# x in 256-column pieces, small loads between the chunks, and the last output tile stored by row block from SyncE's queue

**Trace summary.** The page is one execution under the profiler, slowest core; times in us unless marked ns, Lnnn a source line. Parts: engine busy times, 40 slices in busy tenths (PEclk is TensorE's granted clock), DMA queues, the critical chain, the costliest instruction groups (busy, mean ns, idle before and its releaser), DMA issues.

```text
span 2364.5 us, 30185 instructions
## 1 busy us (share of the span) xinstructions
PE 2343.2 (99%) x10706; PEld 1946.4 (82%) x10706; DVE 1405.2 (59%) x1562; ACT 1071.0 (45%) x1242; POOL 158.8 (7%) x188
## 2 busy tenths in 40 slices
PE   8999999999999999999999999999999999999999
PEld 6788878888888888888888888888888888888887
DVE  4668555566666676444465555555666666665443
ACT  5444554544444444444444456445444444444332
POOL 2224210000000000000011110001000000000000
PEclk9999999999999999999999999999999999999999
DMA  6455456566666665555667665655666666656664
GB/s 205 137 169 161 142 156 192 187 194 195 190 193 191 197 191 192 192 190 189 181 181 194 173 211 152 169 175 184 193 194 192 193 192 193 192 192 203 203 199 137
DMA packets 228196, 435.57 MB, mean 184 GB/s; under 512 B 17444, under 2 KB 17544, under 8 KB 227992
## 3 DMA queue, kind: packets, MB, share of 16 engines
q1 hardware_dynamic: 223040, 429.97, 58.9%
q0 software_dynamic: 752, 4.21, 0.5%
q10 hardware_dynamic: 4328, 0.37, 0.1%
HBM read 432.38 MB, written 2.11 MB: 184 GB/s over the span
## 4 chain that ended last, share of the span: by engine, by line
PE 98%; DVE 1%; ACT 0%; DMA 0%; issue 0%; POOL 0%; DVEq 0%; ACTq 0%
PE acc L336 31%; PE acc L338 31%; PE acc L337 31%; PE tp L306 1%; PE wk L438 1%; DVE w_lo L894 1%; PE wk L490 0%; PE tp L500 0%; DMA xres<-in_x_dram 0%; PE wk L412 0%; PE wk L349 0%; PE wk L350 0%; PE wk L348 0%; PE wk L516 0%; PE wk L517 0%; PE wk L518 0%
## 5 line engine op out<-in xcount | busy, mean ns | idle before, releaser
L894 DVE TENSOR_TENSOR w_lo<-raw,w_hi 128x1024 fp32r<-128x1024 f32 x816 | 1026.8, 1268 | 756.9 <-ACT w_hi L554 756.7
L554 ACT ACTIVATE w_hi<-raw 128x1024 fp32r<-128x1024 f32 x816 | 861.2, 1060 | 1033.6 <-PE acc L338 992.8
L336 PE MATMUL acc<-w_hi,xt_hi 128*128 128x512 f32 x2304 | 904.8, 393 | 5.5 <-DVE w_lo L894 3.9
L338 PE MATMUL acc<-w_hi,xt_lo 128*128 128x512 f32 x2304 | 898.6, 390 | 0.0
L337 PE MATMUL acc<-w_lo,xt_hi 128*128 128x512 f32 x2304 | 898.2, 390 | 0.0
L336 PEld LDWEIGHTS acc<-w_hi,xt_hi 128*128 128x128 f32 x2304 | 433.3, 188 | 97.9 <-DVE w_lo L894 5.0
L338 PEld LDWEIGHTS acc<-w_hi,xt_lo 128*128 128x128 f32 x2304 | 433.1, 188 | 90.4
L337 PEld LDWEIGHTS acc<-w_lo,xt_hi 128*128 128x128 f32 x2304 | 433.4, 188 | 89.5 <-issue 1.0
L336 PE MATMUL acc<-w_hi,ht_hi 128*128 128x512 f32 x704 | 274.4, 390 | 0.0
L338 PE MATMUL acc<-w_hi,ht_lo 128*128 128x512 f32 x704 | 274.1, 389 | 0.0
L337 PE MATMUL acc<-w_lo,ht_hi 128*128 128x512 f32 x704 | 274.1, 389 | 0.0
(11 more groups left out here) (174 smaller groups left out, 906.0 us busy)
## 6 DMA issues: line engine op xcount, KB each, us to landing
raw<-in_ffn_w_gate_dram SPq DMA_DIRECT2D x176, 512.0 KB, 4.4
raw<-in_ffn_w_up_dram SPq DMA_DIRECT2D x176, 512.0 KB, 4.3
raw<-in_ffn_w_down_dram SPq DMA_DIRECT2D x176, 512.0 KB, 4.3
raw<-in_fox_w_in_dram SPq DMA_DIRECT2D x128, 512.0 KB, 5.1
raw<-in_gla_w_in_dram SPq DMA_DIRECT2D x96, 512.0 KB, 4.1
raw<-in_gla_w_o_dram SPq DMA_DIRECT2D x32, 512.0 KB, 4.4
raw<-in_fox_w_o_dram SPq DMA_DIRECT2D x32, 512.0 KB, 4.2
xres<-in_x_dram SPq DMA_DIRECT2D x4, 512.0 KB, 7.8
```

The lines of the kernel that those rows point to most:

```text
L336: pe.matmul(o, xh, wh, start=(k == 0), stop=False)
L338: last = pe.matmul(o, xl, wh, start=False, stop=(k == chunks * KC_CHUNK - 1))
L554: nc.scalar.activation(w_hi[:, slot, :], raw[:, slot, :], ACT.Copy).then_inc(hi_done, 1)
L894: nc.vector.tensor_tensor(w_lo[:, slot, :], raw[:, slot, :], w_hi[:, slot, :].bitcast(F32), ALU.subtract).then_inc(lo_done, 1)
```

**Timings so far.**

- time, median of 3 runs (lowest, highest): 2366.73 us (2366.46, 2367.95)
- span of the profiled execution: 2364.5 us
- TensorE (PE) busy: 2343.2 us, 99% of the span
- VectorE (DVE) / ScalarE (ACT) busy: 1405.2 us, 59% / 1071.0 us, 45%
- granted clock of TensorE, all slices: 9 tenths or more
- share of PE in the chain that ended last: 98%
- second wait of TensorE for a low half at the start: ends at 18.77 us
- first table load of ScalarE: at 7.62 us, 1.28 us long
- copies of 256 elements, ScalarE (L598) / VectorE (L935): 0.39 us / 0.42 us each
- ScalarE's starts of a weight chunk in steady state: 2.72 us apart
- narrow product: from 39.88 us; the second tile's first matmul is at 45.72 us
- low half of the second tile's first chunk: DVE L894, from 42.32 us, 3 copies in 3.58 us
- last matmul: starts at 2358.53 us

**Computes.**

```python
for i in range(2):
    h = rms_norm(x, norm_mix[i])
    x = x + (gla_mixer, fox_mixer)[i](h)      # first product: h @ gla_w_in
    h = rms_norm(x, norm_ffn[i])
    x = x + (silu(h @ w_gate[i]) * (h @ w_up[i])) @ w_down[i]
return x

def rms_norm(x, g):
    return x * lax.rsqrt(jnp.mean(x * x, axis=-1, keepdims=True) + 1e-6) * g
```

**Change tried.** x is loaded in eight pieces of 256 columns, in the order given by `x_before`. Each is turned by four transposes into one half of tp; the first two turns stand before the first chunk, the others before chunks 1 to 6. The small loads on ScalarE's queue, all but the first, stand after chunks 0 to 3, and a copy of two elements on ScalarE stands at the start. In the last chunk of the last tile of the second down projection the matmuls go by row block; each block is added by itself, and stored from SyncE's queue. The counts of `staged` and of the turns are renumbered to match; of that only some lines are shown.

```diff
@@ -205,7 +205,9 @@
         landed = [sem(f"chunk_landed_{s}") for s in range(SLOTS)]
         hi_done, lo_done, chunk_used = sem("hi_done"), sem("lo_done"), sem("chunk_used")
-        x_landed = [sem(f"x_landed_{t}") for t in range(DT)]
+        x_landed = [sem(f"x_landed_{h}") for h in range(CH)]
+        half_turned, half_hi, half_lo = sem("x_half_turned"), sem("x_half_hi"), sem("x_half_lo")
+        rows_summed, last_stored = sem("last_rows_summed"), sem("last_rows_stored")
         mix_rows_landed, rows_landed, small_landed = sem("norm_mix_landed"), sem("rows_landed"), sem("small_landed")
         narrow_landed = [sem("gla_narrow_landed"), sem("fox_narrow_landed")]
         ident_made, masks_made, consts_made = sem("ident_made"), sem("masks_made"), sem("consts_made")
...
@@ -274,11 +275,15 @@
                         load(w_down[layer], j % HCH * KC_CHUNK * P, i * (2 * N) + j // HCH * N,
                              Lin(c_down, 2 * HCH, i), j)
+            def load_x(h):
+                s = slice(h * KC_CHUNK * P, (h + 1) * KC_CHUNK * P)
+                sp.dma_start(xres[:, :, s], x[0, :, s].rearrange("(b p) n -> p b n", p=P)) \
+                    .then_inc(x_landed[h], 16)
+            x_before = {0: (0,), 1: (1,), 2: (2,), 3: (3,), 4: (4, 5), 5: (6,), 6: (7,)}
             for j in range(2 * CH):
-                if j < DT:
-                    sp.dma_start(xres[:, :, j * N:(j + 1) * N],
-                                 x[0, :, j * N:(j + 1) * N].rearrange("(b p) n -> p b n", p=P)) \
-                        .then_inc(x_landed[j], 16)
+                for h in x_before.get(j, ()):
+                    load_x(h)
                 load(gla_w_in[0], j % CH * KC_CHUNK * P, j // CH * N, Lin(C["gla_in"]), j)
             project(gla_w_in[0], 2 * N, 2 * QT + 2 * DT - 2, C["gla_in"] + 2 * CH)
             project(gla_w_o[0], 0, DT, C["gla_o"])
...
@@ -287,6 +292,10 @@
             project(fox_w_in[0], 3 * D + FH, DT, C["fox_in"] + 3 * DT * CH)
             project(fox_w_o[0], 0, DT, C["fox_o"])
             swiglu(1, C["ffn1"], C["down1"])
+            for b in range(TB):
+                sp.wait_ge(staged, G["ffn1"] + FT + DT + b)
+                sp.dma_start(out[0, b * P:(b + 1) * P, (DT - 1) * N:DT * N], stage[:, b, :]).then_inc(last_stored, 16)
+            sp.wait_ge(last_stored, 16 * TB)
         @block.tensor
...
@@ -295,19 +304,15 @@
                 wait(pe, tp_hi, n)
                 wait(pe, tp_lo, n)
-                src = stage[:, :, :]
-                if n.reg is None and n.base < DT:
-                    pe.wait_ge(x_landed[n.base], 16)
-                    src = xres[:, :, n.base * N:(n.base + 1) * N]
-                else:
-                    wait(pe, staged, n + (1 - DT))
+                wait(pe, staged, n + 1)
                 for kk in range(N // P):
                     for b in range(TB):
-                        last = pe.transpose(tp[:, kk, b * P:(b + 1) * P], src[:, b, kk * P:(kk + 1) * P],
+                        last = pe.transpose(tp[:, kk, b * P:(b + 1) * P], stage[:, b, kk * P:(kk + 1) * P],
                                             ident[:, :])
                 last.then_inc(turned, 1)
-            def tile(pair, c, off, hi, lo, chunks=CH, turn_n=None, mid=None, before=None, ready=None):
+            def tile(pair, c, off, hi, lo, chunks=CH, turn_n=None, mid=None, before=None, ready=None,
+                     rows_first=False):
                 for j in range(chunks):
...
@@ -326,16 +331,20 @@
                         wait(pe, tp_lo, turn_n + 1)
                     slot = (c.base + off + j) % SLOTS
                     wait(pe, lo_done, c + (off + j + 1))
-                    for r in range(KC_CHUNK):
+                    order = [(r, b) for r in range(KC_CHUNK) for b in range(TB)]
+                    if rows_first and j == chunks - 1:
+                        order = [(r, b) for b in range(TB) for r in range(KC_CHUNK)]
+                    for r, b in order:
                         k = j * KC_CHUNK + r
                         wh = w_hi[:, slot, r * N:(r + 1) * N]
                         wl = w_lo[:, slot, r * N:(r + 1) * N]
-                        for b in range(TB):
-                            o = acc[:, pair, b, :]
-                            xh, xl = hi[:, k, b * P:(b + 1) * P], lo[:, k, b * P:(b + 1) * P]
-                            pe.matmul(o, xh, wh, start=(k == 0), stop=False)
-                            pe.matmul(o, xh, wl, start=False, stop=False)
-                            last = pe.matmul(o, xl, wh, start=False, stop=(k == chunks * KC_CHUNK - 1))
+                        o = acc[:, pair, b, :]
+                        xh, xl = hi[:, k, b * P:(b + 1) * P], lo[:, k, b * P:(b + 1) * P]
+                        pe.matmul(o, xh, wh, start=(k == 0), stop=False)
+                        pe.matmul(o, xh, wl, start=False, stop=False)
+                        last = pe.matmul(o, xl, wh, start=False, stop=(k == chunks * KC_CHUNK - 1))
+                        if rows_first and j == chunks - 1 and (r, b) == (KC_CHUNK - 1, 0):
+                            last.then_inc(rows_summed, 1)
                     last.then_inc(chunk_used, 1)
             def narrow_product(hi, lo, which):
...
@@ -377,15 +386,28 @@
                 for t in range(DT):
                     tile(t % 2, Lin(c_down), t * HCH, ht_hi, ht_lo, HCH,
                          turn_n=Lin(g_down - 1 + t) if t and g_down is not None else None,
-                         ready=g_up + FT if t == 0 else None)
+                         ready=g_up + FT if t == 0 else None, rows_first=g_down is None and t == DT - 1)
+            def half_turn(h):
+                if h >= 2:
+                    pe.wait_ge(half_hi, h - 1)
+                    pe.wait_ge(half_lo, h - 1)
+                pe.wait_ge(x_landed[h], 16)
+                for kk in range(KC_CHUNK):
+                    for b in range(TB):
+                        k = KC_CHUNK * h + kk
+                        last = pe.transpose(tp[:, 2 * (h % 2) + kk, b * P:(b + 1) * P],
+                                            xres[:, b, k * P:(k + 1) * P], ident[:, :])
+                last.then_inc(half_turned, 1)
             pe.wait_ge(ident_made, 1)
-            turn(Lin(0))
             pe.wait_ge(mix_rows_landed, 16)
             pe.transpose(wk[:, 0, 0:GAIN_FFN0], grow[0:GAIN_FFN0, :], ident[0:GAIN_FFN0, 0:GAIN_FFN0]) \
                 .then_inc(rows_turned, 1)
-            turn(Lin(1))
+            half_turn(0)
+            half_turn(1)
             def first_turns(j):
...
@@ -393,11 +415,10 @@
                     pe.wait_ge(gains_ready, 1)
                     pe.wait_ge(rows_landed, 16 * ROW_LOADS)
                     pe.transpose(wk[:, 0, 0:84], grow[:, :], ident[0:84, 0:84]).then_inc(rows_turned, 1)
-                if j in (2, 4):
-                    turn(Lin(j // 2 + 1))
-                if j % 2 == 0:
-                    pe.wait_ge(tp_hi, j // 2 + 1)
-                    pe.wait_ge(tp_lo, j // 2 + 1)
+                if 1 <= j < CH - 1:
+                    half_turn(j + 1)
+                pe.wait_ge(half_hi, j + 1)
+                pe.wait_ge(half_lo, j + 1)
             levels = ["diag", "far"] + list(LEVELS)
...
@@ -462,7 +483,7 @@
             jobs[slots[first + 4]] = lambda: turn(Lin(gy + 2))
             for t in range(2 * QT + 2 * DT):
                 tile(t % 2, Lin(C["gla_in"]), t * CH, xt_hi, xt_lo,
-                     turn_n=Lin(DT - 1 + t) if 1 <= t <= 2 * QT else None, mid=jobs.get((t, 1)),
+                     turn_n=Lin(t - 1) if 1 <= t <= 2 * QT else None, mid=jobs.get((t, 1)),
                      before=first_turns if t == 0 else None)
                 if t == 0:
                     narrow_product(wn_hi, wn_lo, 0)
...
@@ -680,12 +701,38 @@
                     (BIAS_G, gla_b_g2[0].rearrange("(k p) -> k p", p=P)),
                     (GAIN_QK, fox_q_gain.to_broadcast([DT, P])), (GAIN_QK + DT, fox_k_gain.to_broadcast([DT, P]))]
             assert len(rows) == ROW_LOADS + 1
-            for r0, src in rows:
+            def load_rows(r0, src):
                 ac.dma_start(grow[r0:r0 + src.shape[0], :], src) \
                     .then_inc(rows_landed if r0 else mix_rows_landed, 16)
-            ac.dma_start(w_g2[:, :], gla_w_g2[0]).then_inc(small_landed, 16)
-            ac.dma_start(b_f[:, :], fox_b_f.rearrange("a h -> h a")).then_inc(small_landed, 16)
-            load_narrow(wn, gla_w_in[0][:, 2 * KD + 2 * D:2 * KD + 2 * D + R], 0)
+            load_rows(*rows[0])
+            ac.wait_ge(consts_made, 1)
+            nc.scalar.activation(act[:, 0, 0:2], nhalf[:, 0:2], ACT.Copy)
+            def small_loads(j):
+                if j == 0:
+                    load_rows(*rows[1])
+                    load_rows(*rows[2])
+                elif j == 1:
+                    load_rows(*rows[3])
+                    load_rows(*rows[4])
+                    load_rows(*rows[5])
+                elif j == 2:
```

(54 more changed lines are left out.)

**After the run.** About level: a run takes 0.19% less time than it did.

The changed kernel takes 2363.12 us (median of 19 runs, 2362.24 to 2364.01) against 2366.73 us (19 runs, 2366.28 to 2370.18). The medians differ by 3.6 us, 0.15%. The ratio is 0.9981 with an interval of 0.9975 to 0.9987; it shows a little more than the medians because 9 of the 19 runs of before lie at 2367.9 us or above and no run of after is spread so far. The traced run of the changed kernel took 2362.39 us, near the fastest of its 19.

The account below looks back on a forecast made before the run. The prediction took TensorE, 99% busy, to bound the kernel, so only its late start, waits in its stream and the tail count. 2366.7 - 2.7 (head) - 1.5 (tail) = 2362.5; predicted 2362.6 us, range 2360.9 to 2364.8.

Parts of the forecast that it names:

- the likeliest case: Whole kernel: a time within 0.2% of before, chance 0.63, against 0.34 for faster and 0.03 for slower.
- What bounds the head: Head: TensorE's late start and waits put into its stream; at the second tile, the row scale and low half's split.
- a loop that was to hold without a wait: Head, between chunks: turn to next chunk's low half 3.1 us, as long as a chunk (2.7) with its turn.
- An earlier first matmul, by 5 us: Start: first matmul near 9.0 us instead of 13.94, from a smaller piece, fewer transposes and copies, and the early table load.
- 0.6 us for slow first matmuls: First matmuls, 0.43 us apart and later 0.23: they cost perhaps 0.6 us more.
- 2.7 us of turns against 1.9: Between the chunks: six turns of four transposes take 2.7 us, where two of eight took 1.9.
- A gain of 3.6 to 4.4 us at the last turn: Last turn of x: what is left there of the earlier start after turns and slow first matmuls, 3.6 to 4.4 us.
- The row scale gives back 1.4 us of the head's gain: Before the second tile: split after 12.7 us, TensorE after 11.3, a new wait of 1.4 us; net head gain 2.7.
- No gap in the matmuls behind 18.77 us: Kernel before: TensorE 99% busy, its matmuls following one another without a gap from 18.77 us.
- 1.5 us at the tail: Behind the last matmul: about 0.6 of the add's 1.23 us stays, store 4.0 to perhaps 3.2, hand-over 0.25 less; gain 1.5.
- The strongest other side: Early loads: 1 KB pieces slow them, every chunk waits 1 us, head loses 7 us, time 2369.5; chance of slower 0.03.

**Why the gain was 3.6 us.**

The main cause has two halves. At the start the changed kernel gains 1.96 us, at the end 1.88 us; the spans differ by 3.84 us, and from the second output tile to the last matmul nothing moves (1.96 us ahead, then 1.92). Of the 5.45 us by which the first matmul came earlier only those 1.96 are left: 1.2 us went into slow first matmuls, 1.55 into the turns between the chunks and their waits, and 1.8 into waits ahead of the second output tile, which needs ScalarE's row scale, and this hangs on the last turn of x, now put two chunks later; 1.06 us came from an old wait that is gone. The tail is shown by a run: with it alone put back as it was, the 5.97 us behind the last matmul were back, and the kernel took 2365.4 us instead of 2363.1 (of these 2.3 us the tail is 1.88). The head is shown by the marks of the traces; by the medians it is worth 1.2 us alone, with an interval that just reaches no gain.

**The forecast** was 2362.6 us, 2.7 us from the head and 1.5 from the tail. The time, 2363.12 us, lies in its range and within 0.2% of before, the likeliest case. What bounds the head was named rightly. One step of the head was wrong (a loop that was to hold without a wait), a term was left out, and the sizes of both halves were off, in opposite directions, so that the total came so near is in part luck.

**An earlier first matmul, by 5 us.** It was 5.45 us (13.94 to 8.49). The rows give its parts: x's first piece 1.51 us (forecast 0.8), the shorter turn 0.81 (1.0), the table load 1.30 (1.3), two copies less on ScalarE 0.71 (0.8), two less on VectorE 0.72, and 0.40 behind the start of VectorE's subtraction, where the old kernel's second turn had ended last. With the table load put back behind the first turn, the first matmul came at 9.58 us, the second tile 0.68 us later, and the time was 0.85 us longer. In the old kernel an early table load alone brought the second tile forward by 0.84 us. That is 35 to 45% of what the head gained; the rest comes with the smaller pieces. The Trainium skill (ScalarE: Activation LUTs, What ACT_TABLE_LOAD costs) states about 1283 ns for the load; the trace agrees, with 1.28 us.

**0.6 us for slow first matmuls.** This term was mis-sized. The matmuls of the first chunk start 0.43 us apart instead of 0.23, in all 11 steps where five did before: 1.2 us more (the first step has 0.33 us extra, each other 0.2). With 18 spare transposes in TensorE's idle time the trace, of the slowest run, has only 3 slow steps and the second tile 1.11 us earlier, and the median was 2360.6 us. In a run with the same head and the old tail there were 8 slow steps, so this cost also changes from run to run.

**2.7 us of turns against 1.9, and a loop that just holds.** The loop did not hold. The forecast put 3.1 us from a turn to the low half of the next chunk, as long as a chunk with its turn, and no wait. In the trace it is 3.70 us (turn at 13.62, low half done at 17.32), and at every second turn TensorE waits for it:

```profile
16.09 1.23 DVE L940 TENSOR_TENSOR w_lo<-raw,w_hi 128x1024 fp32r<-128x1024 f32 x1
...
16.82 0.60 PE L401 MATMUL tp<-ident,xres 128*128 128x128 f32 x4
17.46 0.47 PE L343 MATMUL acc<-w_hi,xt_hi 128*128 128x512 f32 x1
...
20.36 0.60 PE L401 MATMUL tp<-ident,xres 128*128 128x128 f32 x4
20.71 0.48 PE L343 MATMUL acc<-w_hi,xt_hi 128*128 128x512 f32 x1
```

Behind the turns at 13.62, 20.36 and 27.00 us the next matmul starts 0.35 to 0.38 us later, behind those at 16.82, 23.56 and 30.23 us 0.60 to 0.64 us later, each time 0.14 us after the subtraction's end. The turn's own length of 0.60 us, whose end is modelled, covers this wait, so the timeline marks none. Without waits six turns would cost the stream 0.44 us each, 2.6 us, as forecast; with the waits it is 3.3 us up to the end of the last turn. The two of before cost 0.88 each (a step of 1.03 and one of 0.31 us instead of two of 0.23), 1.75 us. The term was 0.8 us in the forecast and came to 1.55.

**A gain of 3.6 to 4.4 us at the last turn.** TensorE is through it at 30.7 us (30.23 and a turn of 0.44); the same point of the stream stood at 34.4 before (28.11, a turn of 0.87, two chunks). This is 3.75 us and inside the forecast, but only since a term that it left out makes up for the two above: the old stream's wait near 18 us, 0.79 us idle and 1.06 with the matmuls' new start, is gone. 5.45 - 1.2 - 1.55 + 1.06 = 3.76. The terms that the forecast named add up to the lower end alone (5 - 0.8 - 0.6 = 3.6), and its 2.7 us for the head start from some 4.1; no term accounts for the difference.

**The row scale gives back 1.4 us of the head's gain.** This was right in kind and too small: 1.8 us are given back (3.75 less 1.96). ScalarE copies the eighth chunk only after the last turn, then squares x, and GpSimd makes the scale. From the start of the last turn to the second tile it is 13.37 to 13.39 us in all five traces that have the new start and the squares behind the eighth chunk, whenever that turn starts (29.12 to 30.91 us): what the head gains is what brings the last turn forward. That ScalarE's two marks stand where they stood before the change, 31.99 and 41.16 us against 31.98 and 41.16, is a coincidence: the last turn starts 2.12 us later and the way from it is 2.11 us shorter. TensorE had some 2 us to spare ahead of the second tile (its low half was due at 43.5 us, the matmul came at 45.56), and that spare time is used up. It now waits 0.24 us at the seventh chunk, idles 0.64 us at the eighth and 0.50 us at the ninth, and each of the two idle times costs about 0.25 us beyond it, as the old one near 18 us did (0.79 idle, 1.06 in all). With the squares placed between the chunks the second tile's high half started at 37.45 us, the wait of 0.50 us was gone, and the kernel took 2361.6 us. No run put the last turn back to an earlier chunk.

**No gap in the matmuls behind 18.77 us.** The forecast read the old kernel so. Its trace has three waits of TensorE between 107 and 121 us, 0.61, 2.51 and 1.62 us, and the changed kernel has them too (0.61, 2.49, 1.52). They cost both traces the same, but runs differ there by up to 2.8 us, and that is likely why the old kernel's times fall into two groups; no trace of its upper group was taken.

**1.5 us at the tail.** It was 1.88 us. The add shrank by 0.54 us (forecast 0.6), and from its end to the span's end it is 2.97 us instead of 4.31, so 1.34 us went where the forecast had 0.8 for the store and 0.25 for the hand-over. (Its terms add up to 1.65 us; it put 1.5.) With the same two row blocks stored from GpSimd's queue, 1.13 us came back: the queue, not the size, is most of the tail's gain. The Trainium skill (DMA: Bandwidth & Descriptors, Latency and other measured facts) puts the first byte at about 0.6 us on SyncE's path and 1 us on GpSimd's. The measured difference, 1.13 us from the add's end to the end of the program, has the same sign and is larger; the traces don't show its parts.

**The strongest other side**, 1 us of waiting in every chunk from 1 KB pieces, did not come: TensorE waited for the halves of chunks 0.43 us at the first, 0.64 at the eighth and 0.50 at the ninth, and about 0.25 at the third, the fifth and the seventh.

The sum of the forecast's errors: 0.7 us too much at the head, half of it at the last turn and half in what the row scale gives back, and 0.4 too little at the tail. What stays open is why the kernel with the squares between the chunks gains 1.5 us by the medians, where its trace shows 0.7 us behind the last turn and the second tile only 0.26 us earlier, and why the one with the spare transposes gains 2.5 us, where its trace shows 1.1.

**What to carry to other kernels.**

When a start is moved forward, look for what else the next stage waits on, and for where in the stream that begins: here the row scale hangs on the last turn of x, which the change put two chunks later, so the gain ended with what TensorE had to spare there. A timeline's idle time can miss a wait that a modelled length covers; compare the starts. A last store is worth splitting so that only its last part stands behind the last matmul, and on a queue whose store ends sooner. Judge differences of a few tenths of a per cent by marks in the timeline, stage by stage, since two medians can differ by a stretch of slow matmuls that the change did not touch.

**What the runs showed of the hardware.**

**Slow matmuls at a granted clock of 1.00.** In the windows view of the changed kernel (us; busy time and count of PE, PEld, DVE, ACT, POOL; granted clock; DMA share; GB/s) the stretch of slow matmuls at the start reads like a stretch with 0.23 us between matmuls, and a slow stretch later on does not:

```profile
8.00:12.00 4.00, 3.57 (x9) 2.81 (x9) 2.45 (x4) 1.78 (x3) 0.00 (x0) 1.00 1.07 393
...
18.00:22.00 4.00, 4.00 (x22) 3.33 (x21) 2.23 (x4) 2.25 (x5) 0.00 (x0) 1.00 0.64 160
...
114.00:116.00 2.00, 2.00 (x7) 1.54 (x6) 2.00 (x1) 0.00 (x0) 2.00 (x1) 0.53 0.63 227
```

At the start the counts tell it, 9 matmuls in 4 us against 22, and the clock's column does not; near 115 us, with the same spacing of 0.43 us, the column has 0.53 (and 0.50 in the kernel before from 116 to 118 us). Half of 2.4 GHz is the 1.2 GHz level. The Trainium skill (TensorE: Matmul & The Clock Gate, Back-to-back issue gap) has the gap as N / 1.2 ns at the low level, 427 ns for 512 columns; the trace agrees in its spacing, 0.42 to 0.43 us, at the start too, where the column reads 1.00.

**The same stall costs 0 or 2.8 us.** Near 114 and 119 us TensorE is idle twice, 2.5 and 1.5 to 3.15 us. If the slow matmuls all lie between the two idle times they fill the second one and cost nothing (the kernel before and the changed one); if they come behind it they cost up to 2.8 us (13 and 14 slow steps with the spare transposes and with the old kernel's early table load). With the old tail there were five slow steps between the two idle times and eight behind the second, for 1.7 us. From the second tile to the turn in the fifth it is 91.1 us in the five traces without this cost and 92.7 to 93.9 in the three with it; from there to the last matmul it is 2221.9 to 2222.2 us in all but one.

**Why TensorE is idle there.** VectorE's subtraction of 1.23 us takes 5.58 us beside GpSimd's work. The timeline of the kernel before:

```profile
112.97 5.43 POOL L1370 TENSOR_TENSOR gla_minz<-gla_minz,gla_dec 128x2048 f32<-128x2048 f32 x1
```

```profile
113.89 5.58 DVE L894 TENSOR_TENSOR w_lo<-raw,w_hi 128x1024 fp32r<-128x1024 f32 x1
119.40 0.68 DVE L1052 TENSOR_SCALAR gla_kT<-tp 128x512 f32<-128x512 f32 x1
```

The subtraction ends 1.07 us behind GpSimd's operation. The Trainium skill (SBUF — State Buffer, SBUF: two separate sides) has the port pair of the two engines as an exclusive lock that a VectorE operation with two SBUF inputs waits for; the trace fits that, since what stands behind GpSimd's end is about the 1.23 us of the operation alone. No run here removed GpSimd's operation, so this cause is read from the rows and not shown by a change.
